# High and low weight words woven in one tile, half a step off the moving operands, with products read backward

## The chip, the cores and the metric

The kernel runs on one core of a Trainium2 chip. The metric is the device time of one execution in microseconds (us). TensorE (PE in the profile) does the matrix products; VectorE (DVE), ScalarE (ACT) and GpSimd (POOL) do the rest, and SyncE (SP) starts the DMAs. The profile shows a weight load of TensorE (PEld) apart from the product that uses it.

## The reference

Two transformer blocks of depth 1 run one after the other on 512 tokens of width 1024, in float32.

```python
h = rms_norm(x, norm1_g);  proj = h @ w_in            # q k v z a b | pooled | short conv
mixed = concat(gated_deltanet(...), multiscale_pool(...), short_gated_conv(...))
x = x + mixed @ w_out
h = rms_norm(x, norm2_g)
x = x + (silu(h @ w_gate) * (h @ w_up)) @ w_down      # 1024 -> 2816 -> 1024
x = rms_norm(x + sigmoid(x @ ple_gate) * (p @ ple_proj), final_g)
# second block
proj = rmsnorm(x) @ w_in_2
mix = concat(mlstm_chunkwise(...), causal_block_attention(...)) @ w_out_2
x = x + rmsnorm(mix)
y = square(relu(rmsnorm(x) @ w_up_2)) @ w_down_2      # 1024 -> 4096 -> 1024
return x + rmsnorm(y)
```

## The kernel before

Every weight product is done in three passes of TensorE's one-pass float32 format (`F32R`). A weight block of 1024 words per partition is split into a high part (rounded to that format) and a low part (what the rounding left); the activations are split likewise into `ah` and `al` (also `yh`/`yl`, `zh`/`zl`, `ph`/`plo`, `cqh`/`cql`). A product of a 128x128 weight tile with 512 tokens is then three matmuls into one PSUM bank: high weight by high activation, low by high, high by low. In most products the weight tile is the stationary operand, loaded ahead of each matmul, and 512 columns of the activation are the moving operand, streamed past it.

Each block goes through the same steps. SP's DMA brings it into one of three `raw` tiles. ScalarE's copy (L2647) writes its high words to `wh`. GpSimd (L2234, two halves) or, from block `VECTOR_LOW` on, VectorE (L2015) subtracts the high words from the raw ones and writes the low words to `wl`. TensorE waits for `wl_ready` and multiplies. There are three slots of `wh` and `wl`, and a fourth from the second MLP on. The order of the blocks is the list `plan()`.

The functions of TensorE's program that the change touches are `gemm` (L2274 to L2276: most projections and the first MLP), `gemm_triple` (L2295 to L2300), `gemm_pair` (L2322 to L2324), `first_pair` (L2388 to L2392) and the up products of the second MLP (L1331 to L1333). Three kinds of block have the weights as the moving operand, with the activations stationary: the values of the second block (L1105 to L1107), the down products of the second MLP (`triple`, L1343 to L1345) and its last rows (L1379 to L1381). A few full-float32 products without a split (L1227, for instance) stand between them.

All tiles that these products stream start at the same place within 256 bytes. `sb` allots tiles one behind the other, and this line puts the next tile in step with the first weight tile:

```python
top[0] += (offs["wh0"] - top[0]) % 256
```

Of the kernel before, what the change touches and what calls it, by code (L numbers as in the profile page):

```python
# [7 lines left out]
F32 = mybir.dt.float32  # L8
# [8 lines left out]
P = 128  # L17
# [14 lines left out]
RAW, SPLIT = 3, 3  # L32
TRI = P * (NC * (NC + 1) // 2)
# [166 lines left out]
class Plan:  # L200
# [43 lines left out]
def build(nc, ins, out):  # L244
    pl = Plan()
    with ExitStack() as ctx:
# [24 lines left out]
        wh = [sb(f"wh{i}", [P, WB], F32R) for i in range(SPLIT)]  # L271
        wl = [sb(f"wl{i}", [P, WB], F32R) for i in range(SPLIT)]
# [19 lines left out]
        top[0] += (offs["wh0"] - top[0]) % 256  # L292
# [49 lines left out]
        def in_step():  # L342

            top[0] += (offs["wh0"] - top[0]) % 256
# [17 lines left out]
        wh.append(sb("wh3", [P, WB], F32R))  # L362
        wl.append(sb("wl3", [P, WB], F32R))
# [77 lines left out]
        ident = cst[:, C_ID:C_ID + P]  # L441

# [297 lines left out]
        def up_bank(c, j):  # L740
            return bank[(UP0 + KD * c + j) % NBANK]
# [342 lines left out]
        def tensor_second(pe, gemm, gemm_pair, gemm_triple, ssq, transpose4, state):  # L1084
# [10 lines left out]
            def by_token(kinds, idx, mh, ml, blocks, nk, at, width):  # L1095

                for c in range(NC):
# [3 lines left out]
                    for k in range(nk):  # L1101
                        b = blocks[k * len(blocks) // nk]
                        o = at + k % (nk // len(blocks)) * width
                        h, l = wh[pl.slot[b]][:, o:o + width], wl[pl.slot[b]][:, o:o + width]
# [214 lines left out]
            def up_tile(c, j):  # L1319
# [8 lines left out]
                ps, h, l = up_bank(c, j)[:, :], wh[pl.slot[b]], wl[pl.slot[b]]  # L1328
                for k in range(KD):
                    s = slice(k * P, k * P + P)  # L1330
                    nc.tensor.matmul(ps, h[:, s], ah[:, k, :], start=(k == 0), stop=False)  # L1331
                    nc.tensor.matmul(ps, l[:, s], ah[:, k, :], start=False, stop=False)  # L1332
                    last = nc.tensor.matmul(ps, h[:, s], al[:, k, :], start=False, stop=(k == KD - 1))  # L1333
                last.then_inc(gemm_done, 1)

            def triple(b, p, q, u, first, last):

                s = slice((q % 2) * T, (q % 2 + 1) * T)
                tokens = slice(u * P, (u + 1) * P)
                h, l = wh[pl.slot[b]][:, s], wl[pl.slot[b]][:, s]  # L1340
# [31 lines left out]
            def rows_part(b, f, g, tc):  # L1372
# [3 lines left out]
                for i in range(2):  # L1376
                    mh, ml = (y[:, g, ALONE[i, half], u * P:(u + 1) * P] for y in (yhc, ylc))
                    h, l = (w[pl.slot[b]][:, i * T:(i + 1) * T] for w in (wh, wl))
# [345 lines left out]
        def vector_second(dve, link, tile, freed, lower, norm_fill, add_square):  # L1724
# [279 lines left out]
            def weight_low(upto):  # L2004

                while nxt[0] < len(pl.blocks) and pl.last[pl.before[nxt[0]]] <= upto:
# [6 lines left out]
                    s, w = pl.slot[b], block_cols(b)  # L2013
                    full = raw_of(b) if b in pl.nth else quad_tile(*pl.blocks[b][2:])
                    nc.vector.tensor_tensor(wl[s][:, 0:w], full[:, 0:w], wh[s][:, 0:w].bitcast(F32),  # L2015
                                            ALU.subtract).then_inc(wl_ready, 2)
# [198 lines left out]
        def _(pool):  # L2215
# [13 lines left out]
            for b in range(VECTOR_LOW):  # L2229
# [3 lines left out]
                for half in (slice(0, w // 2), slice(w // 2, w)):  # L2233
                    nc.gpsimd.tensor_tensor(wl[pl.slot[b]][:, half], raw[b % RAW][:, half],  # L2234
                                            wh[pl.slot[b]][:, half].bitcast(F32), ALU.subtract).then_inc(wl_ready, 1)
# [8 lines left out]
        def _(pe):  # L2244
            state = dict(t=0)

            def gemm(kind, idx, mov=None, ready=None, order=None, part=None, into=None):
# [12 lines left out]
                h, l = wh[pl.slot[b]], wl[pl.slot[b]]  # L2260
# [3 lines left out]
                for n, k in enumerate(order or range(nk)):  # L2264
# [15 lines left out]
            def gemm_triple(first, fill):  # L2280
# [8 lines left out]
                for k in range(KD):  # L2289
                    c = slice(k * P, k * P + P)  # L2290
                    pe.wait_ge(ah_ready, KD * fill + k + 1)
                    for u in range(t, t + 3):
                        b = pl.tiles[u][2]
                        ps = bank[u % NBANK][:, :]
                        nc.tensor.matmul(ps, wh[pl.slot[b]][:, c], ah[:, k, :], start=(k == 0), stop=False)  # L2295
                        nc.tensor.matmul(ps, wl[pl.slot[b]][:, c], ah[:, k, :], start=False, stop=False)
                    pe.wait_ge(al_ready, KD * fill + k + 1)
                    for u in range(t, t + 3):
                        b = pl.tiles[u][2]
                        last = nc.tensor.matmul(bank[u % NBANK][:, :], wh[pl.slot[b]][:, c], al[:, k, :], start=False,  # L2300
                                                stop=(k == KD - 1))
# [3 lines left out]
            def gemm_pair(first, second, ready, order=None, between={}):  # L2305
# [10 lines left out]
                for n, k in enumerate(order or range(KD)):  # L2316
                    pe.wait_ge(ready[0], ready[1] + n + 1)
                    c = slice(k * P, k * P + P)
                    for u in (t, t + 1):
                        b = pl.tiles[u][2]  # L2320
                        ps = bank[u % NBANK][:, :]
                        nc.tensor.matmul(ps, wh[pl.slot[b]][:, c], ah[:, k, :], start=(n == 0), stop=False)  # L2322
                        nc.tensor.matmul(ps, wl[pl.slot[b]][:, c], ah[:, k, :], start=False, stop=False)
                        last = nc.tensor.matmul(ps, wh[pl.slot[b]][:, c], al[:, k, :], start=False, stop=(n == KD - 1))  # L2324
# [49 lines left out]
            def first_pair():  # L2374
# [5 lines left out]
                for k, u in [(0, 0), (1, 0), (0, 1), (1, 1)] + [(k, u) for k in range(2, KD) for u in range(2)]:  # L2380
# [6 lines left out]
                    c = slice(k * P, k * P + P)  # L2387
                    nc.tensor.matmul(bank[u][:, :], wh[u][:, c], zh[:, k, :], start=(k == 0), stop=False)  # L2388
                    nc.tensor.matmul(bank[u][:, :], wh[u][:, c], zl[:, k, :], start=False, stop=False)
                    for j in low.get(k, ()):  # L2390
                        c = slice(j * P, j * P + P)
                        last = nc.tensor.matmul(bank[u][:, :], wl[u][:, c], zh[:, j, :], start=False,  # L2392
# [228 lines left out]
        def _(act):  # L2621
# [13 lines left out]
            def split(upto, most=None):  # L2635

                stop = len(pl.blocks) if most is None else nxt[0] + most
                while nxt[0] < stop and nxt[0] < len(pl.blocks) and (pl.before[nxt[0]] is None or pl.last[pl.before[nxt[0]]] <= upto):
# [6 lines left out]
                    if b in pl.nth:  # L2645
                        act.wait_ge(raw_loaded[pl.nth[b] % RAW], landed(b))
                        nc.scalar.copy(wh[pl.slot[b]][:, 0:w], raw_of(b)[:, 0:w]).then_inc(wh_ready, 1)  # L2647
                    else:
# [7 lines left out]
                        nc.scalar.copy(wh[pl.slot[b]][:, :], quad_tile(p, h)[:, :]).then_inc(wh_ready, 1)  # L2656
# [694 lines left out]
```

## Time and profile before

| | us |
|---|---|
| median of 3 runs (lowest, highest) | 1300.91 (1297.99, 1301.15) |
| span of the profiled execution, first to last instruction | 1301.5 |
| TensorE matmul busy in it | 1264.1 |
| VectorE, ScalarE, GpSimd busy | 687.3, 557.3, 400.8 |

The profiled execution is not one of the three timed runs; its span is taken as its own time, and stands 0.6 us above their median. Matmuls overlap in the pipeline, so their mean durations are longer than the step from one start to the next: the pace of TensorE is read from starts. The granted clock is 1.00 where TensorE has its full 2.4 GHz, and 0.50 at 1.2 GHz.

### The profile page before, as it was taken

The page shows a single profiled execution, that of the slowest core. Times are in us where ns is not written, and L with a number is a line of the kernel's source. Part 1 is how long each engine was busy: PE and PEld are TensorE (multiplying, and loading weights), DVE is VectorE, ACT ScalarE, POOL GpSimd, SP SyncE. Part 2 cuts the span into 40 slices and gives each one's busy share as a digit, 9 for nine tenths or more (in the row PEclk, how much of TensorE's full clock was granted, in tenths as well). Part 3 has the DMA queues.
Part 4 walks back from the last instruction along what each step waited for, and adds up shares of the span by engine and source line. Part 5 has one row for each costly group of instructions (what it writes and reads, how often), then busy time and mean ns, then how long its engine had stood idle before and what let it go on. Part 6 is the DMA issues. An engine that isn't in the chain of part 4 may idle for free.

```text
span 1301.5 us, 15335 instructions
## 1 busy us (share of the span) xinstructions
PE 1264.1 (97%) x5883; PEld 1003.9 (77%) x5883; DVE 687.3 (53%) x975; ACT 557.3 (43%) x849; POOL 400.8 (31%) x306
## 2 busy tenths in 40 slices
PE   7999999999999999999999998999989999999998
PEld 5777886878888888888888765655667888888886
DVE  4977434352236312211496444476467858668636
ACT  5596325352222212222464433655356355453442
POOL 4434532645555544544564431211400000000000
PEclk9999999999999999999999998999988999999999
DMA  6423121323333333332442231101216251512431
GB/s 178 155 57 95 50 65 49 113 75 113 98 97 97 97 99 96 97 94 85 113 97 76 72 64 49 49 33 33 81 37 205 79 182 33 178 49 65 146 114 65
DMA packets 193775, 118.10 MB, mean 91 GB/s; under 512 B 22740, under 2 KB 182688, under 8 KB 193320
## 3 DMA queue, kind: packets, MB, share of 16 engines
q1 hardware_dynamic: 192600, 114.17, 30.2%
q10 hardware_dynamic: 976, 2.90, 0.6%
q8 instruction: 47, 0.77, 0.2%
q14 instruction: 24, 0.20, 0.0%
q0 software_dynamic: 128, 0.07, 0.0%
HBM read 112.65 MB, written 4.47 MB: 90 GB/s over the span
## 4 chain that ended last, share of the span: by engine, by line
PE 82%; DVE 6%; ACT 3%; issue 1%; POOL 1%; DMA 0%; SPq 0%; DVEq 0%; ACTq 0%
PE bank L2274 14%; PE bank L2275 14%; PE bank L2276 14%; PE bank L1331 4%; PE bank L1333 4%; PE bank L1332 4%; PE aux L1345 3%; PE aux L1344 3%; PE aux L1343 3%; PE aux L1167 1%; PE bank L1227 1%; PE aux L1155 1%; PE aux L1243 1%; PE aux L1169 1%; DVE cc L1753 1%
## 5 line engine op out<-in xcount | busy, mean ns | idle before, releaser
L2234 POOL TENSOR_TENSOR wl<-raw,wh 128x512 fp32r<-128x512 f32 (+1 forms) x282 | 382.5, 1380 | 543.1 <-ACT wh L2647 543.1
L2647 ACT CAST wh<-raw 128x1024 fp32r<-128x1024 f32 (+1 forms) x177 | 183.2, 1039 | 293.9 <-PE bank L2276 239.5
L2274 PE MATMUL bank<-ah,wh 128*128 128x512 f32 x656 | 262.1, 399 | 0.5 <-DVE craw L3057 0.4
L2276 PE MATMUL bank<-al,wh 128*128 128x512 f32 x656 | 256.1, 390 | 0.0
L2275 PE MATMUL bank<-ah,wl 128*128 128x512 f32 x656 | 256.0, 390 | 0.0
L2274 PEld LDWEIGHTS bank<-ah,wh 128*128 128x128 f32 x656 | 123.4, 188 | 31.6 <-issue 6.5
L2276 PEld LDWEIGHTS bank<-al,wh 128*128 128x128 f32 x656 | 123.4, 188 | 26.0
L2275 PEld LDWEIGHTS bank<-ah,wl 128*128 128x128 f32 x656 | 123.5, 188 | 25.8 <-issue 1.2
L998 DVE TENSOR_TENSOR y<-bank,sg 128x512 f32<-128x512 f32 x22 | 15.2, 692 | 156.0 <-PE bank L2276 150.5
L2274 PE MATMUL bank<-yh,wh 128*128 128x512 f32 x240 | 93.5, 389 | 0.0
L2275 PE MATMUL bank<-yh,wl 128*128 128x512 f32 x240 | 93.4, 389 | 0.0
L2276 PE MATMUL bank<-yl,wh 128*128 128x512 f32 x240 | 93.4, 389 | 0.0
L1331 PE MATMUL bank<-ah,wh 128*128 128x512 f32 x232 | 91.9, 396 | 0.0
L1333 PE MATMUL bank<-al,wh 128*128 128x512 f32 x232 | 91.3, 393 | 0.0
L1332 PE MATMUL bank<-ah,wl 128*128 128x512 f32 x232 | 91.2, 393 | 0.0
L2015 DVE TENSOR_TENSOR wl<-raw,wh 128x1024 fp32r<-128x1024 f32 x36 | 44.0, 1223 | 47.0 <-ACT wh L2647 46.8
L1040 DVE TENSOR_TENSOR x<-bank,x 128x512 f32<-128x512 f32 x24 | 16.6, 692 | 95.5 <-PE bank L2276 95.5
L1343 PE MATMUL aux<-wh,yhc 128*128 128x512 f32 x168 | 65.4, 389 | 0.0
L1344 PE MATMUL aux<-wl,yhc 128*128 128x512 f32 x168 | 65.4, 389 | 0.0
L1345 PE MATMUL aux<-wh,ylc 128*128 128x512 f32 x168 | 65.4, 389 | 0.0
L929 ACT ACTIVATE sg<-bank 128x512 f32<-128x512 f32 x22 | 13.2, 599 | 96.3 <-PE bank L2276 91.4
L2274 PEld LDWEIGHTS bank<-yh,wh 128*128 128x128 f32 x240 | 45.0, 188 | 9.8 <-DVE yl L2975 0.4
(468 smaller groups left out, 2225.2 us busy)
## 6 DMA issues: line engine op xcount, KB each, us to landing
raw<-in_w_up SPq DMA_DIRECT2D x54, 512.0 KB, 3.9
raw<-in_w_in SPq DMA_DIRECT2D x39, 512.0 KB, 3.9
raw<-in_w_down SPq DMA_DIRECT2D x24, 512.0 KB, 3.8
raw<-in_w_gate SPq DMA_DIRECT2D x22, 512.0 KB, 3.8
raw<-in_w_out SPq DMA_DIRECT2D x16, 512.0 KB, 3.6
quad_z<-in_w_down SPq DMA_DIRECT2D x12, 512.0 KB, 4.9
raw<-in_ple_gate SPq DMA_DIRECT2D x8, 512.0 KB, 3.8
raw<-in_w_down SPq DMA_DIRECT2D x8, 384.0 KB, 3.4
```

Of the source, the lines that this page charges most:

```text
L1331: nc.tensor.matmul(ps, h[:, s], ah[:, k, :], start=(k == 0), stop=False)
L1332: nc.tensor.matmul(ps, l[:, s], ah[:, k, :], start=False, stop=False)
L1333: last = nc.tensor.matmul(ps, h[:, s], al[:, k, :], start=False, stop=(k == KD - 1))
L1343: nc.tensor.matmul(ps, mh, h, start=first, stop=False)
L1344: nc.tensor.matmul(ps, mh, l, start=False, stop=False)
L1345: return nc.tensor.matmul(ps, ml, h, start=False, stop=last)
L2015: nc.vector.tensor_tensor(wl[s][:, 0:w], full[:, 0:w], wh[s][:, 0:w].bitcast(F32), ALU.subtract).then_inc(wl_ready, 2)
L2234: nc.gpsimd.tensor_tensor(wl[pl.slot[b]][:, half], raw[b % RAW][:, half], wh[pl.slot[b]][:, half].bitcast(F32), ALU.subtract).then_inc(wl_ ...
L2274: nc.tensor.matmul(ps, h[:, c:c + P], mh[:, k, :], start=(n == 0), stop=False)
L2275: nc.tensor.matmul(ps, l[:, c:c + P], mh[:, k, :], start=False, stop=False)
L2276: last = nc.tensor.matmul(ps, h[:, c:c + P], ml[:, k, :], start=False, stop=(n == nk - 1))
L2647: nc.scalar.copy(wh[pl.slot[b]][:, 0:w], raw_of(b)[:, 0:w]).then_inc(wh_ready, 1)
```

## The change

The high and the low tile of a slot become one tile `ws`, 32 words longer than both. In a woven block word 2m is the high word of column m and word 2m + 1 the low one, within each group of 128 columns. The woven part starts 32 words (128 bytes) off the moving operands, counted within 256 bytes. All blocks whose weights are stationary are woven, but for those of the key and value up-projection (`ukv`). The products of a woven block read the moving operand from its last column to its first, and write the PSUM bank from its last column to its first, so that each result stands where it stood. The other blocks keep their high words followed by their low words, in step with the moving operands as before.

The writers follow: ScalarE's copy writes every other word, and the subtraction reads every other word and writes the words between. On every engine the same instructions stand in the same order as before (5102 rows on TensorE, 866 on VectorE, 730 on ScalarE, 166 on GpSimd, 245 on SP); only operands differ.

```diff
+SHIFT = 32
+HIGH, LOW = 0, 1
...
+        self.woven = [what[0] not in ("quad", "ukv") and not (what[0] == "mat" and (
+            what[1] == "w_down_2" or what[1] == "w_in_2" and what[5] == 256)) for what in self.blocks]
...
-        wh = [sb(f"wh{i}", [P, WB], F32R) for i in range(SPLIT)]
-        wl = [sb(f"wl{i}", [P, WB], F32R) for i in range(SPLIT)]
+        ws = [sb(f"ws{i}", [P, 2 * WB + SHIFT], F32R) for i in range(SPLIT)]
...
+        def lead(slot, shift):
+
+            return (shift - (offs[f"ws{slot}"] - offs["ah"]) // 4) % (2 * SHIFT)
+
+        def w_blocks(b, part, first, end):
+
+            slot = pl.slot[b]
+            if pl.woven[b]:
+                at = lead(slot, SHIFT)
+                words = ws[slot][:, at + 2 * first:at + 2 * end].rearrange("p (j m part) -> p part j m", part=2, m=P)
+                return words[:, part]
+            at = lead(slot, 0) + WB * part
+            return ws[slot][:, at + first:at + end].rearrange("p (j m) -> p j m", m=P)
+
+        def w_stationary(b, part, col):
+
+            return w_blocks(b, part, col, col + P)[:, 0, :]
+
+        def w_moving(b, part, first, end):
+
+            assert not pl.woven[b]
+            at = lead(pl.slot[b], 0) + WB * part
+            return ws[pl.slot[b]][:, at + first:at + end]
+
+        def backward(ap):
+            return ap[:, ::-1]
...
-                    nc.tensor.matmul(ps, h[:, c:c + P], mh[:, k, :], start=(n == 0), stop=False)
-                    nc.tensor.matmul(ps, l[:, c:c + P], mh[:, k, :], start=False, stop=False)
-                    last = nc.tensor.matmul(ps, h[:, c:c + P], ml[:, k, :], start=False, stop=(n == nk - 1))
+                    h, l = w_stationary(b, HIGH, c), w_stationary(b, LOW, c)
+                    turn = backward if pl.woven[b] else (lambda ap: ap)
+                    to, mhk, mlk = turn(ps), turn(mh[:, k, :]), turn(ml[:, k, :])
+                    nc.tensor.matmul(to, h, mhk, start=(n == 0), stop=False)
+                    nc.tensor.matmul(to, l, mhk, start=False, stop=False)
+                    last = nc.tensor.matmul(to, h, mlk, start=False, stop=(n == nk - 1))
...
-                    nc.gpsimd.tensor_tensor(wl[pl.slot[b]][:, half], raw[b % RAW][:, half],
-                                            wh[pl.slot[b]][:, half].bitcast(F32), ALU.subtract).then_inc(wl_ready, 1)
+                    nc.gpsimd.tensor_tensor(w_blocks(b, LOW, *half), by_blocks(raw[b % RAW][:, slice(*half)]),
+                                            w_blocks(b, HIGH, *half).bitcast(F32), ALU.subtract).then_inc(wl_ready, 1)
...
-                        nc.scalar.copy(wh[pl.slot[b]][:, 0:w], raw_of(b)[:, 0:w]).then_inc(wh_ready, 1)
+                        nc.scalar.copy(w_blocks(b, HIGH, 0, w), by_blocks(raw_of(b)[:, 0:w])).then_inc(wh_ready, 1)
```

## Rows read from the trace of the kernel before

**Rows 1.** The page: busy time by engine, and the chain that ended last.

```profile
PE 1264.1 (97%) x5883; PEld 1003.9 (77%) x5883; DVE 687.3 (53%) x975; ACT 557.3 (43%) x849; POOL 400.8 (31%) x306
...
PE 82%; DVE 6%; ACT 3%; issue 1%; POOL 1%; DMA 0%; SPq 0%; DVEq 0%; ACTq 0%
```

**Rows 2.** Busy time by stage: start:end, length, then each engine's busy us (instructions).

```profile
0.00:250.00 250.00, 237.06 (x1352) 191.00 (x1353) 146.15 (x243) 132.94 (x216) 104.25 (x88) 0.99 0.34 95
250.00:700.00 450.00, 449.81 (x1971) 368.83 (x1970) 163.80 (x185) 140.39 (x181) 223.14 (x164) 1.00 0.33 94
700.00:950.00 250.00, 234.73 (x1060) 161.02 (x1058) 139.28 (x251) 119.07 (x232) 73.40 (x55) 0.96 0.21 58
950.00:1250.00 300.00, 297.34 (x1306) 246.01 (x1307) 213.23 (x262) 149.89 (x189) 0.00 (x0) 0.98 0.35 111
...
300.00:650.00 350.00, 349.98 (x1544) 289.47 (x1543) 104.07 (x119) 88.22 (x105) 176.03 (x134) 1.00 0.34 97
```

**Rows 3.** Timeline of TensorE in the first MLP: start us, us, instruction.

```profile
399.68 0.39 PE L2276 MATMUL bank<-al,wh 128*128 128x512 f32 x1
399.90 0.39 PE L2274 MATMUL bank<-ah,wh 128*128 128x512 f32 x1
399.91 0.19 PEld L2275 LDWEIGHTS bank<-ah,wl 128*128 128x128 f32 x1
400.13 0.39 PE L2275 MATMUL bank<-ah,wl 128*128 128x512 f32 x1
...
402.85 0.39 PE L2275 MATMUL bank<-ah,wl 128*128 128x512 f32 x1
```

**Rows 4.** The same view at the 256-column products of the values.

```profile
732.75 0.28 PE L1105 MATMUL bank<-wh,ah 128*128 128x256 f32 x1
...
735.87 0.28 PE L1107 MATMUL bank<-wh,al 128*128 128x256 f32 x1
```

**Rows 5.** The granted clock of a short stretch (0.50 here), and its timeline.

```profile
951.00:954.40 3.40, 3.40 (x9) 2.64 (x8) 3.27 (x6) 1.73 (x3) 0.00 (x0) 0.50 0.16 47
```

```profile
951.05 0.63 PE L2296 MATMUL bank<-ah,wl 128*128 128x512 f32 x1
951.48 0.63 PE L2295 MATMUL bank<-ah,wh 128*128 128x512 f32 x1
...
953.18 1.48 PE L2300 MATMUL bank<-al,wh 128*128 128x512 f32 x3
```

**Rows 6.** Two records of a full-float32 product in the timeline; mean of one record.

```profile
852.35 1.02 PE L1227 MATMUL bank<-kf,qf 128*128 128x512 f32 x2
```

```profile
L1227 PE MATMUL bank<-kf,qf 128*128 128x512 f32 x16 | 8.2, 593 | 0.0
```

**Rows 7.** Groups of instructions: the woven products and their loads; xcount, busy, mean ns.

```profile
L2274 PE MATMUL bank<-ah,wh 128*128 128x512 f32 x656 | 262.1, 399 | 0.5 <-DVE craw L3057 0.4
...
L2275 PEld LDWEIGHTS bank<-ah,wl 128*128 128x128 f32 x656 | 123.5, 188 | 25.8 <-issue 1.2
...
L2274 PE MATMUL bank<-yh,wh 128*128 128x512 f32 x240 | 93.5, 389 | 0.0
...
L1331 PE MATMUL bank<-ah,wh 128*128 128x512 f32 x232 | 91.9, 396 | 0.0
...
L2322 PE MATMUL bank<-ah,wh 128*128 128x512 f32 x48 | 20.1, 418 | 2.3 <-DVE al L2975 2.1 <-POOL wl L2234 0.2
```

**Rows 8.** Shares of the chain by line, in the four stages of rows 2.

```profile
by line: PE bank L2274 10.8%; PE bank L2276 10.1%; PE bank L2275 10.1%; issue 2.3%; PE aux L2504 2.2%; ACT AT L2834 1.9%; DVE outer L3197 1.8%; DVE vb L3199 1.7%; PE aux L2522 1.6%; PE aux L2455 1.4%; PE aux L2587 1.4%; PE aux L2511 1.4%; P
...
by line: PE bank L2274 30.0%; PE bank L2275 30.0%; PE bank L2276 29.9%; PE bank L2322 1.5%; PE bank L2324 1.4%; PE bank L2323 1.4%; PE aux L2339 0.8%; POOL wl L2234 0.7%; ACT wh L2647 0.4%; PE aux L2336 0.4%; issue 0.3%; ACT pp L917 0.3%; A
...
by line: PE bank L2274 9.6%; PE bank L2275 8.9%; PE bank L2276 8.9%; PE aux L1167 5.2%; PE bank L1227 5.0%; PE aux L1155 4.8%; PE aux L1243 4.2%; PE aux L1169 4.0%; DVE cc L1753 3.9%; PE aux L2274 3.4%; PE aux L2276 2.5%; PE aux L2275 2.5%;
...
by line: PE bank L1331 16.5%; PE bank L1332 16.4%; PE bank L1333 16.4%; PE aux L1345 12.7%; PE aux L1344 12.7%; PE aux L1343 12.7%; PE bank L2295 2.2%; PE bank L2296 2.1%; PE bank L2300 1.9%; DVE rstd L1979 1.6%; PE aux L2344 1.2%; issue 0.
```

**Rows 9.** Groups of the writers of the weight tiles.

```profile
L2234 POOL TENSOR_TENSOR wl<-raw,wh 128x512 fp32r<-128x512 f32 x266 | 365.9, 1400 | 523.5 <-ACT wh L2647 523.5
...
L2647 ACT CAST wh<-raw 128x1024 fp32r<-128x1024 f32 x169 | 176.4, 1048 | 265.6 <-PE bank L2276 211.3 <-PE aux L1345 16.6 <-PE aux L1381 15.2
...
L2015 DVE TENSOR_TENSOR wl<-raw,wh 128x1024 fp32r<-128x1024 f32 x36 | 44.0, 1223 | 47.0 <-ACT wh L2647 46.8
```

More of the change, by code:

```diff
@@ L289, in build @@
         free = top[0]
-        top[0] += (offs["wh0"] - top[0]) % 256
+        top[0] += (offs["ws0"] - top[0]) % 256
         kT = sb("kT", [P, H, T])
@@ L1377, in rows_part @@
                     mh, ml = (y[:, g, ALONE[i, half], u * P:(u + 1) * P] for y in (yhc, ylc))
-                    h, l = (w[pl.slot[b]][:, i * T:(i + 1) * T] for w in (wh, wl))
+                    h, l = (w_moving(b, part, i * T, (i + 1) * T) for part in (HIGH, LOW))
                     nc.tensor.matmul(ps, mh, h, start=(g == 0 and i == 0), stop=False)
@@ L2232, in _ @@
                 w = block_cols(b)
-                for half in (slice(0, w // 2), slice(w // 2, w)):
-                    nc.gpsimd.tensor_tensor(wl[pl.slot[b]][:, half], raw[b % RAW][:, half],
-                                            wh[pl.slot[b]][:, half].bitcast(F32), ALU.subtract).then_inc(wl_ready, 1)
+                for half in ((0, w // 2), (w // 2, w)):
+                    nc.gpsimd.tensor_tensor(w_blocks(b, LOW, *half), by_blocks(raw[b % RAW][:, slice(*half)]),
+                                            w_blocks(b, HIGH, *half).bitcast(F32), ALU.subtract).then_inc(wl_ready, 1)
                 if b == Y_CLEARED:
@@ L2293, in gemm_triple @@
                         b = pl.tiles[u][2]
-                        ps = bank[u % NBANK][:, :]
-                        nc.tensor.matmul(ps, wh[pl.slot[b]][:, c], ah[:, k, :], start=(k == 0), stop=False)
-                        nc.tensor.matmul(ps, wl[pl.slot[b]][:, c], ah[:, k, :], start=False, stop=False)
+                        ps = backward(bank[u % NBANK][:, :])
+                        nc.tensor.matmul(ps, w_stationary(b, HIGH, k * P), backward(ah[:, k, :]), start=(k == 0), stop=False)
+                        nc.tensor.matmul(ps, w_stationary(b, LOW, k * P), backward(ah[:, k, :]), start=False, stop=False)
                     pe.wait_ge(al_ready, KD * fill + k + 1)
@@ L2299, in gemm_triple @@
                         b = pl.tiles[u][2]
-                        last = nc.tensor.matmul(bank[u % NBANK][:, :], wh[pl.slot[b]][:, c], al[:, k, :], start=False,
-                                                stop=(k == KD - 1))
+                        last = nc.tensor.matmul(backward(bank[u % NBANK][:, :]), w_stationary(b, HIGH, k * P),
+                                                backward(al[:, k, :]), start=False, stop=(k == KD - 1))
                         if k == KD - 1:
@@ L2317, in gemm_pair @@
                     pe.wait_ge(ready[0], ready[1] + n + 1)
-                    c = slice(k * P, k * P + P)
                     for u in (t, t + 1):
                         b = pl.tiles[u][2]
[L2321 to L2324, printed above, removed]
+                        ps = backward(bank[u % NBANK][:, :])
+                        nc.tensor.matmul(ps, w_stationary(b, HIGH, k * P), backward(ah[:, k, :]), start=(n == 0), stop=False)
+                        nc.tensor.matmul(ps, w_stationary(b, LOW, k * P), backward(ah[:, k, :]), start=False, stop=False)
+                        last = nc.tensor.matmul(ps, w_stationary(b, HIGH, k * P), backward(al[:, k, :]),
+                                                start=False, stop=(n == KD - 1))
                         if n == KD - 1:
@@ L2386, in first_pair @@
                         pe.wait_ge(wl_ready, 4)
-                    c = slice(k * P, k * P + P)
-                    nc.tensor.matmul(bank[u][:, :], wh[u][:, c], zh[:, k, :], start=(k == 0), stop=False)
-                    nc.tensor.matmul(bank[u][:, :], wh[u][:, c], zl[:, k, :], start=False, stop=False)
+                    h = w_stationary(u, HIGH, k * P)
+                    to = backward(bank[u][:, :])
+                    nc.tensor.matmul(to, h, backward(zh[:, k, :]), start=(k == 0), stop=False)
+                    nc.tensor.matmul(to, h, backward(zl[:, k, :]), start=False, stop=False)
                     for j in low.get(k, ()):
-                        c = slice(j * P, j * P + P)
-                        last = nc.tensor.matmul(bank[u][:, :], wl[u][:, c], zh[:, j, :], start=False,
+                        last = nc.tensor.matmul(to, w_stationary(u, LOW, j * P), backward(zh[:, j, :]), start=False,
                                                 stop=(j == KD - 1))
@@ L2655, in split @@
                             act.wait_ge(quad_combined, combined(c, p, h))
-                        nc.scalar.copy(wh[pl.slot[b]][:, :], quad_tile(p, h)[:, :]).then_inc(wh_ready, 1)
+                        nc.scalar.copy(w_blocks(b, HIGH, 0, WB), by_blocks(quad_tile(p, h)[:, :])).then_inc(wh_ready, 1)
                     nxt[0] += 1
```

31 lines of the change are left out of this document (15 added, 16 removed).

## The prediction

> **What bounds the kernel now.** I read the page first. TensorE is busy 97% of the span, and 82% of the chain that ended last lies on it [rows 1]. The stages tell where that holds without a gap: TensorE is busy for all but 0.2 us of the 450 us from 250 to 700, all but 2.7 us of the 300 us from 950 to 1250, and loses 13 us in the first 250 us and 15 us between 700 and 950 [rows 2]. In the two stages of the MLPs the other engines have room: VectorE has most to do in the second, 213 of 300 us.
>
> Being busy does not mean being at the peak, so the next thing to read is the pace, from start to start. In the first MLP 14 products with 512 columns take from 399.68 to 402.85, or 226.4 ns each [rows 3], and 1544 of them fill 350.0 us, 226.7 ns each [rows 2]. At the full clock of 2.4 GHz, one column a cycle, 512 columns would take 213.3 ns. So 13.3 ns are left over, 6% of each product. Three rows tell what kind of time that is:
>
> - Products with 256 columns start 26 steps apart between 732.75 and 735.87, 120.0 ns each [rows 4]. Their columns take 106.7 ns, and again 13.3 ns are left. The excess comes once a product, and not once a column.
> - Where the granted clock is 0.50 (1.2 GHz), five steps take from 951.05 to 953.18, 426 ns each [rows 5], and 512 columns at that clock take 426.7 ns. The excess is gone.
> - A product in full float32 moves 512 columns in two records. The second starts 1.02 - 0.593 = 0.43 us behind the first [rows 6], or 427 ns, two cycles a column, with the clock at its full level. The excess is again too small to see (between 0 and 5 ns, by the rounding of the row).
>
> The Trainium skill says otherwise. "TensorE: Matmul & The Clock Gate", section "Step-by-step: what each phase is for", has it that TensorE reads the moving operand and the weights through two independent ports, so that loading the next weights takes no read bandwidth from the running product. By that rule nothing can be won by placement, and the time stays at 1301 us. The trace shows a product slowed by something that goes away at half the read rate, which speaks against the rule, but no row of it moves an operand to another place. The rule stays a rival below.
>
> **The change, part by part.** No instruction is added, removed or moved.
>
> *Stationary operand at every second word, 128 bytes off.* A load now spans 1024 bytes of a partition where it spanned 512, and the moving operand beside it 2048 in 213.3 ns. If the load takes one weight column for every two columns that move, both pass the same number of bytes in a time, and two streams half a 256-byte step apart stay apart to the end, provided that they run the same way. Before, the load passed half as many bytes, and the moving operand overtook it.
>
> *Reading from the last column to the first.* This matters only if a load itself runs from its last column. No row shows which way it runs. Neighbours stay neighbours in SBUF and in the PSUM bank, so by itself I cost the turn at nothing. Its bounds are taken with those of the load.
>
> What a load at every second word costs no row shows. The bounds: below, the whole 13.3 ns go and a product takes 213.3 ns. Above, the cost of meeting doubles with the bytes that a load spans, 13.3 ns more, 240 ns. [...] I take the value that the rows without a meeting show, a left-over of 0 to 5 ns, in the middle: 2.5 ns, so 215.8 ns a product and 10.8 ns saved. The same page of the Trainium skill, section "Wait — 56ns, not 53.3ns?", states N / 2.4 + 2.5 ns back to back at the full clock, measured there as 215.7 ns at 512 columns. That agrees with this value, while the 226.7 ns measured here lie above it.
>
> *How many products, and on which chain.* The woven products are 656 + 240 + 232 + 48 for each of three passes [rows 7], 3528, and 360 more in groups of 32 and fewer, 3888 in all. Those off the chain do not count, so I take each stage's share of the chain that lies on them [rows 8] and divide by 226.7 ns:
>
> - 0 to 250: 31.0% or 77.5 us, 342 products. They save 3.7 us.
> - 250 to 700: 94.3% or 424 us, 1872 products. They save 20.2 us.
> - 700 to 950: 35.8% or 89.5 us, 395 products. They save 4.3 us.
> - 950 to 1250: the up products alone have 49.3% or 148 us, 652 products. They save 7.0 us. The 6.2% of `gemm_triple` stand at the low clock [rows 5] and save nothing.
>
> The sum is 35.2 us, and 1301.5 - 35.2 = **1266 us** (the median of the runs lies 0.6 us under that span, which I don't correct for). If all 3888 saved 10.8 ns it would be 42 us; with the whole 13.3 ns, 52 us. If the first and third stage gave nothing, because waits on VectorE and ScalarE end there whatever the fillers take, 27 us.
>
> *What the cover hides.* ScalarE's copy now writes, and the subtraction reads and writes, at 8-byte steps. No row here has such a step. A block costs ScalarE 1.05 us and GpSimd 2 x 1.40 us [rows 9], against 24 products of 215.8 ns = 5.18 us on TensorE. I cost the step at nothing: below there is nothing to gain, and above, at twice the time, ScalarE's 2.1 us are still covered. GpSimd's 5.6 us are not: then 0.42 us a block would go over to TensorE, over the 133 blocks of [rows 9] up to 56 us. I take the lower bound, because nothing in the rows speaks for a price and the cover holds until a half takes over 2.59 us; the rest stays in the tail. At the start of a stage, where TensorE waits for GpSimd (0.7% of the chain from 250 to 700 [rows 8]), a dearer step would be paid at once. VectorE's 36 blocks of 1.22 us could take half as long again, 22 us, inside the 87 us that it is idle in the second MLP [rows 2, 9].
>
> **The rivals.**
>
> *The meeting is only made shorter.* The two streams are in step only if the load's column rate is exactly half. Otherwise they drift and meet for part of the way. With half the excess left the chain saves 18 us: 1283.
>
> *Nothing changes.* The 13.3 ns are a swap of weights in the array that this format pays, and full float32 hides under its second cycle. For it speaks that the excess is the same to the tenth at 256 and 512 columns and in all lines. Against it speaks the half clock, where a swap of a fixed number of cycles would cost 27 ns and nothing is seen. Then the time is 1301, 1297 to 1305.
>
> *It gets slower.* The load fetches twice the bytes for the same words, and each piece that it fetches stops the moving operand as before. Then the excess is 26.7 ns, 3261 products of the chain pay 13.3 ns more, and the time is 1301.5 + 43 = 1345. It decides as soon as the new excess is over 13.3 ns; at the half clock it wouldn't be seen at all. For it speaks that the rows have only packed loads, so that nothing shows a spread one to be free. Against it speaks that the load has a 213 ns product to hide in. GpSimd over 2.59 us would end on this side as well.
>
> **How the numbers follow.** The full effect has 63%, with a range of its own from 1256 to 1277 (45 us to 25 us saved, from the sums above). Half has 11% (1277 to 1297), nothing 11%, slower 15%. The range of 1256 to 1304 leaves out the slower case and a little at the fast end. About 0.3%, 4 us, is what a measurement of this kernel can tell from no change. Faster by more than that: 74%; within it: 11%; slower: 15%.
>
> **What would show it.** The step of 24 products in the first MLP should read 215 to 217 ns, and stay at 226.7 in the down products of the second MLP (L1343 to L1345 of before) and 120.0 at 256 columns, which aren't woven. The stage from 250 to 700 should shorten by some 20 us and that from 950 to 1250 by 7, with no wait of TensorE for GpSimd in between; GpSimd's 1.40 us and ScalarE's 1.05 us a block should stand. At the half clock the pace should not move. The prediction fails if the woven products keep 226.7 ns, or if they are quick and the engines that split the weights are not.

## The result and the profile after

The changed kernel takes 1319.46 us (1318.90 to 1320.30) against 1300.81 us, in four runs each: a ratio of 1.0145, 95% interval 1.0131 to 1.0160. It is slower by 18.7 us, where 35 us less was forecast, and lies above the range (1256 to 1304). The span of the profiled execution is 1317.0 us, 15.5 us over the 1301.5 us of before.

The page, its busy times and the chain, answers to [rows 1]:

```profile
PE 1279.9 (97%) x5883; PEld 1023.2 (78%) x5883; DVE 667.4 (51%) x975; ACT 573.8 (44%) x849; POOL 403.8 (31%) x306
...
PE 84%; DVE 6%; ACT 2%; issue 1%; POOL 0%; DMA 0%; SPq 0%; DVEq 0%; ACTq 0%
```

TensorE is what it was, busy through, and still ends the chain. The stretch from 300 to 650 us, columns as in [rows 2], holds only woven products:

```profile
300.00:650.00 350.00, 350.00 (x1502) 292.50 (x1501) 78.90 (x111) 86.33 (x92) 172.97 (x130) 1.00 0.33 95
```

In the same 350 us stand 1502 products in place of 1544, so one takes 233.0 ns and not 226.7. The timeline of the first MLP, to set beside [rows 3], then that of the down products of the second MLP, which are not woven, and last a few woven steps with the granted clock of their stretch, 0.50, to set beside [rows 5]:

```profile
399.58 0.40 PE L2308 MATMUL bank<-ah,ws 128*128 128x512 f32 x1
399.81 0.40 PE L2309 MATMUL bank<-ah,ws 128*128 128x512 f32 x1
...
403.08 0.40 PE L2308 MATMUL bank<-ah,ws 128*128 128x512 f32 x1
```

```profile
1052.85 0.39 PE L1375 MATMUL aux<-ws,yhc 128*128 128x512 f32 x1
...
1054.93 0.39 PE L1375 MATMUL aux<-ws,yhc 128*128 128x512 f32 x1
...
1059.91 0.39 PE L1376 MATMUL aux<-ws,yhc 128*128 128x512 f32 x1
```

```profile
965.50 0.63 PE L2328 MATMUL bank<-ah,ws 128*128 128x512 f32 x1
...
967.21 1.48 PE L2333 MATMUL bank<-al,ws 128*128 128x512 f32 x3
```

```profile
961.70:968.50 6.80, 3.99 (x10) 3.19 (x11) 6.36 (x9) 3.05 (x5) 0.55 (x1) 0.50 0.27 80
```

Fifteen woven steps take 3.50 us, 233.3 ns each. Twenty-two steps that aren't woven take 4.98 us, 226.4 ns each, as before; the nine ahead of them, right behind a woven block, still take 231 ns (1052.85 to 1054.93). At 1.2 GHz four woven steps take 1.71 us, 427 ns each (426 before): there the change costs nothing. At the full clock the left-over of a woven product over its 213.3 ns has gone from 13.3 to 20.0 ns, 32 to 48 cycles. Instead of 10.8 ns saved, 6.7 ns are added.

The writers and the loads, to set beside [rows 9] and the load of [rows 7]; behind the count stand busy us, mean ns of one, and the waits:

```profile
L2266 POOL TENSOR_TENSOR ws<-raw,ws 128x512 fp32r<-128x512 f32 x266 | 369.1, 1411 | 533.4 <-ACT ws L2680 533.3
...
L2680 ACT CAST ws<-raw 128x1024 fp32r<-128x1024 f32 x169 | 193.1, 1147 | 265.4 <-PE bank L2310 212.2 <-PE aux L1377 16.2 <-PE aux L1413 15.2
L2308 PEld LDWEIGHTS bank<-ah,ws 128*128 128x128 f32 x656 | 127.6, 195 | 30.0 <-issue 5.5
```

GpSimd's half stays at 1.41 us (1.40), ScalarE's copy costs 9% more, and a load is recorded with 195 ns (188). The writers don't bind: in the profiled execution TensorE waits 1.7 us in all for GpSimd's words (2.3 us before).

The sum, by the prediction's own count of 3261 woven products on the chain: 3261 x 6.7 ns = 21.7 us. The count can be tried where both traces stand at the full clock throughout. From product 1350 to product 3300 (250 to 695 us of before) the lag of the changed kernel, read from the starts of the same instructions in the two traces, grows from 4.1 to 16.5 us, by 12.4 us; the 1872 products counted for 250 to 700 us would cost 12.5 us. The stage of 450 us, to set beside [rows 2]:

```profile
250.00:700.00 450.00, 449.98 (x1923) 373.37 (x1923) 142.15 (x177) 143.25 (x174) 224.79 (x164) 1.00 0.33 94
```

Over the whole kernel the spans differ by 15.5 us only. The rest goes with the granted clock. Of before, four stretches that stand at 1.2 GHz, then the same places of after:

```profile
13.40:16.80 3.40, 2.97 (x8) 1.99 (x7) 1.97 (x4) 3.40 (x9) 3.40 (x4) 0.50 0.46 79
726.80:730.20 3.40, 3.33 (x15) 3.33 (x16) 3.35 (x2) 0.00 (x0) 2.94 (x3) 0.50 0.79 213
805.30:819.00 13.70, 13.06 (x21) 6.35 (x22) 3.40 (x7) 5.35 (x11) 2.50 (x2) 0.50 0.00 1
982.80:989.60 6.80, 6.80 (x20) 5.60 (x20) 5.42 (x8) 4.85 (x7) 0.00 (x0) 0.50 0.01 2
```

```profile
12.80:19.60 6.80, 6.17 (x16) 4.50 (x17) 5.02 (x9) 6.80 (x13) 6.31 (x5) 0.50 0.48 99
743.30:746.70 3.40, 3.28 (x27) 3.28 (x28) 3.11 (x2) 0.18 (x2) 3.04 (x3) 1.00 0.82 226
821.80:825.20 3.40, 3.40 (x5) 0.87 (x4) 0.00 (x0) 0.00 (x0) 0.00 (x0) 0.50 0.00 0
996.80:1003.60 6.80, 6.80 (x34) 5.80 (x34) 5.47 (x8) 5.06 (x7) 0.00 (x0) 1.00 0.01 2
```

The third of them (from 805 us) is 13.7 us long before and 3.4 us after; the second and the fourth are at the low clock before and at the full clock after; the first, in the opposite sense, is 3.4 us before and 6.8 us after. The lag of the changed kernel grows to 16.5 us at 695 us (product 3300), shrinks to 13.0 us at 839 us (product 3900), shrinks again from 14.1 to 11.8 us between 983 and 1053 us (products 4500 and 4800), and is 15.5 us at the end. The two drops make 5.8 us, and 15.5 + 5.8 = 21.3 us. That this lies so close to 21.7 is in part luck, since woven products go on adding their time inside the drops, and the longer low stretch at the start is in the lag as well. An execution of the changed kernel takes 1.9 us more than its span (1318.90 and 1317.0 us); if that holds before as well, the profiled one of before took 1303.4 us, 2.6 us over its median, which is why the timed medians differ by more than the spans.

### The profile page after: what moved, and what is told of

It reads as the page before. It is cut to its first block, busy times and chain, and to the rows that moved or that the text cites. A ratio compares the mean times of both kernels' runs of the same rounds, so it can differ in the third digit from the quotient of the medians.

```text
span 1317.0 us, 15335 instructions
## 1 busy us (share of the span) xinstructions
PE 1279.9 (97%) x5883; PEld 1023.2 (78%) x5883; DVE 667.4 (51%) x975; ACT 573.8 (44%) x849; POOL 403.8 (31%) x306
## 4 chain that ended last, share of the span: by engine, by line
PE 84%; DVE 6%; ACT 2%; issue 1%; POOL 0%; DMA 0%; SPq 0%; DVEq 0%; ACTq 0%
PE bank L2308 15%; PE bank L2309 15%; PE bank L2310 15%; PE bank L1364 4%; PE bank L1363 4%; PE bank L1365 4%; PE aux L1377 3%; PE aux L1376 3%; PE aux L1375 3%; PE bank L1259 1%; PE aux L1199 1%; PE aux L1275 1%; DVE cc L1785 1%; PE aux L1187 1%; PE aux L1201 1%
## 5 line engine op out<-in xcount | busy, mean ns | idle before, releaser
L2266 POOL TENSOR_TENSOR ws<-raw,ws 128x512 fp32r<-128x512 f32 (+1 forms) x282 | 385.5, 1391 | 554.1 <-ACT ws L2680 554.1
L2680 ACT CAST ws<-raw 128x1024 fp32r<-128x1024 f32 (+1 forms) x177 | 200.5, 1137 | 294.1 <-PE bank L2310 240.8
L2308 PE MATMUL bank<-ah,ws 128*128 128x512 f32 x656 | 266.5, 406 | 0.1
L2310 PE MATMUL bank<-al,ws 128*128 128x512 f32 x656 | 260.5, 397 | 0.0
L2309 PE MATMUL bank<-ah,ws 128*128 128x512 f32 x656 | 260.5, 397 | 0.0
L2308 PEld LDWEIGHTS bank<-ah,ws 128*128 128x128 f32 x656 | 127.6, 195 | 30.0 <-issue 5.5
L2310 PEld LDWEIGHTS bank<-al,ws 128*128 128x128 f32 x656 | 127.5, 194 | 25.6
L2309 PEld LDWEIGHTS bank<-ah,ws 128*128 128x128 f32 x656 | 127.6, 195 | 25.4 <-issue 1.2
L2308 PE MATMUL bank<-yh,ws 128*128 128x512 f32 x240 | 95.5, 398 | 0.0
L2309 PE MATMUL bank<-yh,ws 128*128 128x512 f32 x240 | 95.3, 397 | 0.0
L2310 PE MATMUL bank<-yl,ws 128*128 128x512 f32 x240 | 95.3, 397 | 0.0
L1363 PE MATMUL bank<-ah,ws 128*128 128x512 f32 x232 | 92.5, 399 | 0.0
L1365 PE MATMUL bank<-al,ws 128*128 128x512 f32 x232 | 92.1, 397 | 0.0
L1364 PE MATMUL bank<-ah,ws 128*128 128x512 f32 x232 | 92.1, 397 | 0.0
L1377 PE MATMUL aux<-ws,ylc 128*128 128x512 f32 x168 | 65.6, 390 | 0.0
L1376 PE MATMUL aux<-ws,yhc 128*128 128x512 f32 x168 | 65.5, 390 | 0.0
L1375 PE MATMUL aux<-ws,yhc 128*128 128x512 f32 x168 | 65.3, 389 | 0.0
```

The costliest lines, as they stand in the source:

```text
L1363: nc.tensor.matmul(ps, h, backward(ah[:, k, :]), start=(k == 0), stop=False)
L1364: nc.tensor.matmul(ps, l, backward(ah[:, k, :]), start=False, stop=False)
L1365: last = nc.tensor.matmul(ps, h, backward(al[:, k, :]), start=False, stop=(k == KD - 1))
L1375: nc.tensor.matmul(ps, mh, h, start=first, stop=False)
L1376: nc.tensor.matmul(ps, mh, l, start=False, stop=False)
L1377: return nc.tensor.matmul(ps, ml, h, start=False, stop=last)
```

## The experiments

Theory 1: the load of the next weights and the moving operand meet in SBUF, and the turn of the moving operand is the part of the change that made it dearer. Rivals: a load costs by the bytes that it spans; the swap of weights in the array costs 13.3 ns and the turn of the bank's writes the rest; the writers' 8-byte steps.

**Sweeps by 16 bytes.** Four kernels keep everything packed and in step, as before the change, but give 64 blocks of the first MLP, four by four, one of 16 offsets each. The pace is read from starts: in the table from a group's first start to that of the next group, in the lines below within a group. The lists of offsets are shortened here.

```diff
+BASE = (False, 0, False)                                     # woven, shift in words, backward
+TRIED = [(False, s, False) for s in range(0, 64, 4)]         # and (False, s, True), (True, s, False), (True, s, True)
...
-                at = lead(slot, SHIFT)
+                at = lead(slot, pl.shift[b])
```

Expected of packed forward: 

> All weight tiles packed and read forward, as before the change, but in the first MLP 64 blocks in 16 groups of four, whose weights start 0, 16, 32, ... 240 bytes off the moving operand within 256. Theory 1 (a load and the moving operand meet in SBUF, and where both start decides it): the pace of a product moves with the offset, by several ns, and at 0 bytes it is 226.7 ns. Theory 2 (a load costs by the bytes that it spans, wherever it starts): 226.7 ns in all 16 groups.

Expected of packed backward: 

> The same 16 offsets with packed weights, but the moving operand and the PSUM bank run from the last column to the first. Theory 1 (place decides): another course over the offsets than forward, its mean not far from it. Theory 2 (bytes spanned decide): 226.7 ns throughout. Theory 3 (the turn itself costs the 6.7 ns that the change added): 233.3 ns throughout.

Expected of woven forward: 

> Woven weights, moving operand forward, the same 16 offsets. Theory 1 (place decides): the pace moves with the offset, between 216 and 240 ns. Theory 2 (bytes spanned decide): 233.3 ns at each offset, as the changed kernel has it backward. Theory 3 (the turn costs): 226.7 ns throughout.

Expected of woven backward: 

> Woven weights, moving operand backward, the same 16 offsets; 128 bytes is the changed kernel. Theory 1 (place decides): 233.3 ns at 128 bytes, and offsets at which it is less, down to 216 ns if load and moving operand run at one speed. Theory 2 (bytes spanned decide): 233.3 ns at each offset. Theory 3 (the turn costs): 233.3 ns throughout.

Measured, the mean ns of a product in the group at each offset in bytes:

| bytes | 0 | 16 | 32 | 64 | 96 | 128 | 176 | 192 | 240 | others |
|---|---|---|---|---|---|---|---|---|---|---|
| packed forward | 226.7 | 226.8 | 233.2 | 233.3 | 234.2 | 233.4 | 230.0 | 228.9 | 226.9 | 231.9 to 233.4 |
| packed backward | 233.4 | 233.3 | 233.3 | 233.3 | 233.3 | 233.4 | 236.6 | 233.3 | 236.6 | 233.3 to 236.6 |
| woven forward | 233.3 | 233.4 | 232.3 | 230.0 | 233.3 | 231.5 | 233.3 | 233.3 | 231.5 | 230.0 to 233.4 |
| woven backward | 233.4 | 233.3 | 233.3 | 233.3 | 233.3 | 233.3 | 233.3 | 233.3 | 236.7 | 233.3 to 233.4 |

The first and the last start of two groups, packed backward in step (95 steps) and woven forward at 64 bytes (95 steps):

```profile
287.47 0.40 PE L2330 MATMUL bank<-ah,ws 128*128 128x512 f32 x1
...
309.64 0.40 PE L2332 MATMUL bank<-al,ws 128*128 128x512 f32 x1
```

```profile
376.37 0.39 PE L2330 MATMUL bank<-ah,ws 128*128 128x512 f32 x1
...
398.22 0.39 PE L2332 MATMUL bank<-al,ws 128*128 128x512 f32 x1
```

That is 22.17 and 21.85 us, 233.4 and 230.0 ns. Read forward, the pace hangs on the place: the bytes spanned are refuted as the cause, since a packed load costs 226.7 or 234 ns by its offset alone. Read backward it is 233.3 or 233.4 ns at 13 of 16 places packed and at 15 woven, and 236.6 or 236.7 at the rest. The turn has its price even where nothing is woven or shifted.

**Each part over the whole kernel.** Four kernels, timed beside before (1301.33 us):

```diff
+BASE = (False, 0, True)      # turn_alone
+BASE = (True, 32, False)     # weave_alone: woven, 128 bytes off, forward
+BASE = (False, 0, False)     # layout_alone
+BASE = (True, 16, False)     # weave_at_64: woven, 64 bytes off, forward
```

Turn alone: 

> All blocks packed and in step as before the change; the products that the change wove read their moving operand and write their bank from the last column to the first. Theory 1 (the turn of the moving operand is what costs): 233.3 ns a product and the same time as the changed kernel, 1317 to 1322 us. Rival (weave or offset cost, the turn adds to them): 226.7 ns and 1301 us.

Weave alone: 

> The changed kernel, woven and 128 bytes off, with all products forward. Theory 1 (the turn costs): by the group at 128 bytes of the forward sweep 231.5 ns a product, 4.8 ns over before on some 3260 products of the chain, 1316 us, faster than the changed kernel by some 4. Rival (the weave costs the 6.7 ns, the turn nothing): 233.3 ns and 1319 us.

Layout alone: 

> One tile a slot, high words followed by low words, in step and forward: nothing of the change but the common tile. Both theories: 226.7 ns and 1301 us within 0.3%. If other time comes out, addresses of other tiles matter.

Weave at 64: 

> Woven, forward, 64 bytes off: the best place of the sweep by 16 bytes with woven weights. Theory 1: 230.0 ns a product, 3.3 ns over before, some 11 us: 1312 us. Rival (what the groups of four blocks show doesn't carry over): outside 1308 to 1316 us.

| | us | ratio to before, 95% |
|---|---|---|
| turn_alone | 1318.09 | 1.0126 (1.0112 to 1.0139) |
| weave_alone | 1312.40 | 1.0091 (1.0074 to 1.0107) |
| layout_alone | 1301.02 | 0.9996 (0.9987 to 1.0005) |
| weave_at_64 | 1316.10 | 1.0110 (1.0096 to 1.0123) |

The stretch from 300 to 650 us in this order, one fence for each kernel:

```profile
300.00:650.00 350.00, 350.00 (x1501) 282.01 (x1500) 98.03 (x113) 80.38 (x94) 167.21 (x130) 1.00 0.33 94
```

```profile
300.00:650.00 350.00, 350.00 (x1514) 295.92 (x1513) 82.49 (x115) 87.68 (x96) 175.97 (x131) 1.00 0.33 95
```

```profile
300.00:650.00 350.00, 349.98 (x1544) 289.55 (x1544) 104.00 (x120) 87.33 (x104) 175.68 (x133) 1.00 0.34 97
```

```profile
300.00:650.00 350.00, 350.00 (x1502) 294.75 (x1501) 79.57 (x113) 85.00 (x93) 173.74 (x129) 1.00 0.33 94
```

The turn alone gives 1501 products and nearly the whole loss: 16.8 of 18.7 us. The weave alone gives 1514 (231.2 ns), as expected, and 11.1 us of loss where 15 were expected. The missing 4 us go with the granted clock, not with the pace: at a mean clock of 0.988 and 0.990, near the 0.990 of most executions of before, the kernel takes 1316.7 and 1316.3 us, and at 0.994 it takes 1311.6 to 1312.4. The two do not add: with the turn, the weave costs nothing more at TensorE (1502). The common tile costs nothing. With the turn alone ScalarE's copies are packed (1.05 us) and the kernel is nearly as slow, so the 8-byte steps of the writers aren't the cause. The last expectation missed: at 64 bytes the first MLP runs at 233.3 ns, and only the second at 230 ns, and the kernel takes 4 us more than the 1312 expected.

**Which turn, and what a load costs.** One kernel turns the moving operand or the bank alone and loads other words; some groups do not compute the reference, as the expectation says.

```diff
+                        h, l = (ws[pl.slot[b]][:, a + i:a + i + 127 * step + 1:step] if step else
+                                ws[pl.slot[b]][:, a + i:a + i + 1].to_broadcast([P, P]) for i in (0, 512))
+                    turn, turn_out = (backward if odd.get(side) else way(b) for side in ("moving", "out"))
...
+                        mhk, mlk = (m[:, k, 0:1].to_broadcast([P, T]) for m in (mh, ml))    # one column
```

> Packed weights; 16 groups of four blocks in the first MLP, the outputs of some of which are not the reference's: only the moving operand backward (0 and 128 bytes off), only the PSUM bank backward (0 and 128), weight loads that read one word 128 times, or every word, every 2nd, 3rd, 4th, 6th, 8th word of the slot; one word at 128 bytes off; one word, and every 8th, with moving operand and bank backward; one moving column read 512 times (0 and 128 bytes off). Theory 1 (load and moving operand meet in SBUF): turning the moving operand alone gives 233.3 ns and turning the bank alone 226.7 (233.3 at 128 bytes off); a load of one word, and a moving column read 512 times, give 214 to 217 ns; wider steps change the pace, up or down. Theory 2 (the excess is a swap of weights in the array, and the rest the turn of the bank's writes): the bank backward gives 233.3 and the moving operand 226.7 ns; a load of one word stays at 226.7 ns, as do the wider steps and the one column.

First and last start, 95 steps apart: the moving operand backward in step, the bank backward in step, a load of one word, a load of every 2nd word.

```profile
288.47 0.40 PE L2342 MATMUL bank<-ah,ws 128*128 128x512 f32 x1
...
310.64 0.40 PE L2344 MATMUL bank<-al,ws 128*128 128x512 f32 x1
...
333.27 0.40 PE L2342 MATMUL bank<-ah,ws 128*128 128x512 f32 x1
...
354.82 0.40 PE L2344 MATMUL bank<-al,ws 128*128 128x512 f32 x1
...
377.37 0.39 PE L2342 MATMUL bank<-ah,ws 128*128 128x512 f32 x1
...
399.38 0.40 PE L2344 MATMUL bank<-al,ws 128*128 128x512 f32 x1
...
421.41 0.39 PE L2342 MATMUL bank<-ah,ws 128*128 128x512 f32 x1
...
443.58 0.40 PE L2344 MATMUL bank<-al,ws 128*128 128x512 f32 x1
```

These are 233.4, 226.8, 231.7 and 233.4 ns. So it is the moving operand, not the bank: written backward, the bank leaves the pace where it was (with the weights 128 bytes off, 233.3 ns for the moving operand and 232.5 for the bank). A load that reads a single word 128 times still costs 18 ns, where theory 1 expected next to none; a load does not get cheaper with fewer bytes, but seems to stand in the way by being there. Steps of 3, 4, 6 and 8 words give 235.5, 235.0, 237.8 and 244.4 ns. Read backward, a load of one word leaves 233.4 ns, the price of the turn unchanged, and one of every 8th word gives 248.0. So this experiment does not show that the 6.7 ns of the turn come from a meeting with the load. A moving operand that is one column read 512 times brings 216.7 ns (the group means), at 0 and at 128 bytes alike.

**How much the moving operand asks for.**

```diff
+                        mhk, mlk = (m[:, k, 0:T // r].unsqueeze(2).to_broadcast([P, T // r, r]) for m in (mh, ml))
+                        to = to.rearrange("p (n r) -> p n r", r=r)
```

> Packed weights in step, forward; 16 groups of four blocks in the first MLP whose outputs are not the reference's. One moving column read 512 times beside loads of every word, every 2nd, 4th and 8th word and of one word; each moving column read 2, 4, 8 and 32 times in a row, then 2 and 4 times with the weights 128 bytes off; a stretch of 256, 64 and 16 columns read over and over, then 64 and 16 with the weights 128 bytes off. Theory 1 (the excess is a meeting of load and moving operand in SBUF, and a load at wide steps is slow by itself only in its own time): 214 to 217 ns beside one column whatever the load's step, and 214 to 217 ns where each column is read 4 times or more, since the moving operand then asks for a quarter of the bytes. Rival (a load at wide steps holds up the product by its own length): beside one column the 8-word step still costs 15 ns more than the packed load.

First and last start, 95 steps apart: one column with a packed load, one column with every 2nd word, one with every 8th, and (full loads again) each column read twice in a row.

```profile
288.32 0.38 PE L2350 MATMUL bank<-ah,ws 128*128 128x512 f32 x1
...
308.91 0.38 PE L2352 MATMUL bank<-al,ws 128*128 128x512 f32 x1
309.13 0.38 PE L2350 MATMUL bank<-ah,ws 128*128 128x512 f32 x1
...
329.71 0.38 PE L2352 MATMUL bank<-al,ws 128*128 128x512 f32 x1
...
352.32 0.40 PE L2350 MATMUL bank<-ah,ws 128*128 128x512 f32 x1
...
374.92 0.40 PE L2352 MATMUL bank<-al,ws 128*128 128x512 f32 x1
...
395.96 0.38 PE L2350 MATMUL bank<-ah,ws 128*128 128x512 f32 x1
...
416.46 0.38 PE L2352 MATMUL bank<-al,ws 128*128 128x512 f32 x1
```

They are 216.7, 216.6, 237.9 and 215.8 ns. As soon as each column is read twice the excess is gone but for 2.5 ns, at 0 and at 128 bytes alike. The expected 4 times were not needed. Beside one column a load of every second word costs nothing, so the woven load by itself is free. At every 4th word (233.3 ns) and every 8th the rival is right: the load holds the product up by itself, at every 8th word by 21 ns where the rival said 15. A stretch of 64 columns read over and over stays at 226.7 ns, and one of 16 columns takes 241.8 ns (232.3 and 238.0 ns with the weights 128 bytes off). So what counts is how fast new words are asked for, and not how much memory is read. Why 16 columns are dearer stays open.

**All places.** The remaining question was whether some other offset sets woven loads and moving operand apart. One block at each of the 64 word offsets, in three kernels; before them the words around 0 in packed form.

```diff
+SPAN = 1
+TRIED = [(True, s, False) for s in range(64)]      # and (True, s, True), (False, s, False)
```

Words around 0: 

> Packed weights and forward reading in the first MLP, 16 groups of four blocks, whose weights start -32, -28, ... +28 bytes off the moving operand within 256 (steps of one word). Theory 1 (a load and the moving operand meet in SBUF, and their places decide how often): 226.7 ns near 0 and 233.3 ns at the outer ends, with a step at a definite word; if a place better than 0 exists near it, a group is under 226 ns. Theory 2 (a load costs by the bytes that it spans): 226.7 ns in all groups, which the sweep by 16 bytes already speaks against.

Woven forward: 

> Woven weights, forward, 64 blocks of the first MLP, one at each word offset 0 to 63 (0 to 252 bytes). Theory 1 (woven weights have a place apart, and the turn hid it): some offsets near 216 ns. Theory 2 (at any place a woven load meets a moving operand that is read at full rate): all offsets between 228 and 240 ns, none under 226.7.

Woven backward: 

> The same with moving operand and bank backward. Theory 1 (a place apart exists): some offsets near 216 ns. Theory 2: 233.3 ns at nearly all offsets, a few at 236 to 240, none under 230.

Packed forward: 

> Packed weights, forward, all 64 word offsets. Theory 2 (the place of before is the best there is): 226.7 ns at 0 and at a few neighbours by 16 bytes, 228 to 238 elsewhere, none under 226. Theory 1 (the place of before was not the best): an offset under 226 ns.

Means of a product over the 64 offsets: woven forward 230.0 to 233.9 ns, woven backward 233.3 to 236.7 ns (233.3 at 57 of them), packed forward 226.8 to 237.6 ns. Around 0, packed, 226.7 to 227.0 ns stand at -28, -4 and 0 bytes, and 228 to 235 elsewhere. No place is under the 226.7 ns of before, and no woven one reaches it. There is no version here that beats before.

**Whether place alone decides.**

> Groups of two blocks in the first MLP. In the first half every second group is woven, forward, 64 bytes off, each time behind a group of another kind; in the second half every second group is packed, in step, forward, each time behind a group of another kind. Theory 1 (two paces are possible at one place, and the one that a stretch falls into hangs on where it comes from): the woven groups show both 230.0 and 233.3 ns. Rival (place alone decides, and the timed kernel with all blocks woven at 64 bytes differs for another reason): 230.0 ns in all of them. Both: the packed groups in step at 226.7 ns; a second pace there, 233.3 ns, would say that the kernel before depends on it too.

All eight woven groups at 64 bytes run at 229.9 to 230.3 ns whatever stands ahead, and the packed ones in step at 226.8 to 228.0 ns. That fits the rival. Yet a whole kernel at 64 bytes has 233.3 ns throughout its first MLP and 230 ns in its second, and packed at 16 bytes gave 226.8 ns in one kernel (the sweep by 16 bytes, behind 0 bytes) and 233.3 in another (the words around 0, behind 12 bytes). So more than the place has a say, and what a group stands behind may be part of it. It is not all: packed at 12 bytes, behind 8 bytes both times, gave 233.3 ns around 0 and 229.7 in the kernel with all places. What else it is stays open.

## Why the prediction was wrong

*The bound and the pace* were read rightly. TensorE is the bound in all these kernels, and its pace makes the difference.

*The 13.3 ns as a meeting of load and moving operand* is borne out. They go when the moving operand asks for each word twice in a row (215.8 ns), with the same loads, and they change with the place of the load alone. A fixed swap of weights, the mechanism of the rival "nothing changes", would have stayed. Where on their way the two meet is not shown. The rule of the Trainium skill, "TensorE: Matmul & The Clock Gate", section "Step-by-step: what each phase is for", by which a load takes no read bandwidth from the running product, disagrees with these runs for this format at the full clock: 226.7 to 234 ns by the offset of the load alone. The floor of 2.5 ns over the columns, which the same page's "Wait — 56ns, not 53.3ns?" gives, is met to 0.1 ns by these 215.8 ns.

*The step that failed first* is the saving, 215.8 ns a product and 10.8 ns less. It stood on the geometry: "two streams half a 256-byte step apart stay apart to the end", argued from equal speeds. Read forward, the woven load at 128 bytes takes 231.5 ns, 4.8 ns more than before, and none of 64 offsets, forward or backward, comes near 216. So even without the turn the kernel takes 1312.40 us, 46 us above the forecast and outside its range. The match of 13.3 ns with 128 bytes was a coincidence as far as these runs tell, for a load of one word, which spans no bytes, pays 18 ns. Which accesses meet, and why the packed load in step pays least, was not found.

*The second step that failed* is "so by itself I cost the turn at nothing". Reading the moving operand backward costs 6.7 ns a product where the load is packed and in step, and alone it accounts for 16.8 of the 18.7 us. On top of the weave it adds 1.8 ns (231.5 to 233.3). The turn was bounded together with the load by a guess about which way a load runs, and no row had a backward read in it. Why the turn costs stays open: its price is gone at 1.2 GHz, like the 13.3 ns, but at the full clock it hardly depends on the place of the load, or on whether the load reads one word or 128.

*The slower rival* had the direction right and its mechanism wrong. It asked 13.3 ns more for twice the bytes; but a load at every second word is free beside one column (216.6 ns), and packed loads cost as much as woven ones at most other offsets.

*The count* of 3261 products held: 12.4 us measured against 12.5 in the stage where the clock does not change. (The shares of its rows for that stage add up to 94.2% and not 94.3, two products fewer.) *The cover of the writers* held: 1.41 us a half on GpSimd, far under the 2.59 us at which it would bind. *Of the signs named*, those at the half clock, on the unwoven products and on the waits for GpSimd in the two MLPs came as said; the pace of the woven products, the shorter stages and ScalarE's 1.05 us (now 1.15) did not.

## What to carry to other kernels

Read the pace from start to start and take off the columns: what is left tells whether loads and moving operand disturb each other, and a probe that reads each moving column twice tells how much of it is contention. Change one of step, place and direction at a time, in groups of a few blocks inside one kernel, before all are changed together; here one execution prices 16 to 64 settings to a tenth of a nanosecond. One setting can have two prices, though, as the 64-byte offset showed, so a price found in such groups still has to be measured over the whole kernel.

## What the runs showed of the hardware that was not expected

The recorded time of a weight load by its step, beside full products: every word, every 2nd, 4th and 8th word, mean ns behind the comma.

```profile
L2343 PEld LDWEIGHTS bank<-ah,ws 128*128 128x128 f32 x32 | 6.0, 188 | 1.3
...
L2343 PEld LDWEIGHTS bank<-ah,ws 128*128 128x128 f32 x31 | 6.0, 193 | 1.2
...
L2343 PEld LDWEIGHTS bank<-yh,ws 128*128 128x128 f32 x30 | 9.3, 310 | 0.0
...
L2343 PEld LDWEIGHTS bank<-ah,ws 128*128 128x128 f32 x31 | 10.2, 329 | 0.0
```

Two words of a 16-byte piece are nearly free, one is not: the rule of the Trainium skill, "Advanced Engine Details and Errata", section "SBUF Cachelines", which asks for two hits on a 16-byte line, agrees with 193 and 310 ns of the load itself; the product beside it pays in both cases (233.4 and 235.0 ns against 226.7).

VectorE's low words of the first MLP (`yl`, L1001 before, L1033 after) fell from 1772 to 737 ns. They did so in every kernel that weaves (788 to 790 ns) and not with the turn alone (1758 ns). GpSimd is still busy beside them in the changed kernel, so it is not that the two no longer overlap. VectorE has room there, so the time doesn't show it; the reason was not looked for.
